# A hybrid RWKV-7 and latent-attention block: recurrence blocks in two layouts, four quadrants per product, rotary key columns in spare rows

**Profile.** The page is one execution under the profiler, slowest core; times in us unless marked ns, Lnnn a source line. Parts: engine busy times, 40 slices in busy tenths (PEclk is TensorE's granted clock), DMA queues, the critical chain, the costliest instruction groups (busy, mean ns, idle before and its releaser), DMA issues. The chain is left out here.

```text
span 1251.8 us, 24804 instructions; the slowest of 8 cores (1241.2 to 1251.8 us)
## 1 busy us (share of the span) xinstructions
PE 1136.0 (91%) x11234; PEld 647.6 (52%) x11234; DVE 532.7 (43%) x845; ACT 309.5 (25%) x595; POOL 129.6 (10%) x62
## 2 busy tenths in 40 slices
PE   4478888999999999999999679997899999999985
PEld 1234446887877777787778546533222222222221
DVE  6757653657576666666665236112011111111112
ACT  3311114233333333333332223201121111111112
POOL 0411102211111111111111320000000000000000
PEclk9777777999999999999999869898899999999999
DMA  9999965245454545454546459799699999999996
GB/s 284 309 303 343 340 221 184 94 170 177 170 178 170 183 169 193 167 195 166 174 172 189 152 194 321 276 331 336 216 303 344 345 331 342 345 332 341 341 335 236
DMA packets 47809, 312.14 MB, mean 249 GB/s; under 512 B 5332, under 2 KB 5332, under 8 KB 15448
## 3 DMA queue, kind: packets, MB, share of 16 engines
q1 hardware_dynamic: 46840, 307.94, 72.5%
q10 hardware_dynamic: 864, 2.62, 0.7%
HBM read 309.49 MB, written 1.05 MB: 248 GB/s over the span
## 5 line engine op out<-in xcount | busy, mean ns | idle before, releaser
L710 DVE CUSTOM_DVE_ANT_0 work<-work,vec 128x2048 f32<-128x2048 f32 x96 | 240.3, 2510 | 50.1 <-DMA work<-in_w_mod 49.7
L1878 DVE SCALAR_TENSOR_TENSOR ff_conved<-ff_ut,vec,ff_conved 128x64 f32<-128x64 f32 x88 | 24.5, 278 | 311.5 <-ACT ff_conved L1806 311.0
L521 POOL TENSOR_TENSOR w_lo<-w_raw,w_hi 128x1024 fp32r<-128x1024 f32 x42 | 103.9, 2476 | 490.0 <-ACT w_hi L541 490.0
L1004 PE MATMUL bank<-h_hi,w_hi 128*128 128x512 f32 x272 | 117.8, 433 | 1.7 <-DVE z L703 1.7
L1004 PE MATMUL bank<-h_hi,w_lo 128*128 128x512 f32 x272 | 117.0, 430 | 0.1
L1004 PE MATMUL bank<-h_lo,w_hi 128*128 128x512 f32 x272 | 111.0, 408 | 0.0
L958 PE MATMUL bank<-z 64*64 64x64 f32 x3072 | 99.2, 219 | 0.7
L958 PEld LDWEIGHTS bank<-z 64*64 64x64 f32 x3072 | 94.5, 136 | 5.9 <-issue 5.9
L976 PE MATMUL bank<-piece,work 128*128 128x320 f32 x128 | 54.8, 590 | 38.3 <-DVE work L716 38.3
L885 DVE TENSOR_TENSOR z<-bank,con 128x512 f32<-128x512 f32 x40 | 27.7, 692 | 137.0 <-PE bank L958 137.0
L1727 PE MATMUL bank<-stream_h,ff_h 128*64 128x512 f32 x328 | 80.7, 614 | 1.9 <-DMA stream_h<-in_w_up 1.9
(11 more groups left out here) (291 smaller groups left out, 1481.6 us busy)
## 6 DMA issues: line engine op xcount, KB each, us to landing
work<-in_w_mod SPq DMA_DIRECT2D x96, 1024.0 KB, 7.4
stream_h<-in_w_up SPq DMA_DIRECT2D x41, 1024.0 KB, 24.0
work<-in_w_up SPq DMA_DIRECT2D x33, 1024.0 KB, 21.2
work<-in_w_down SPq DMA_DIRECT2D x22, 1024.0 KB, 31.3
w_raw<-in_w_in SPq DMA_DIRECT2D x42, 512.0 KB, 6.1
stream_h<-in_w_down SPq DMA_DIRECT2D x15, 1024.0 KB, 26.1
piece<-in_pieces SPq DMA_DIRECT2D x16, 896.0 KB, 10.3
stream_ring<-in_w_up SPq DMA_DIRECT2D x14, 1024.0 KB, 22.8
```

The source lines that it names most:

```text
L521: pool.tensor_tensor(m["w_lo"][:, u % 2, :], m["w_raw"][:, u % 2, :], m["w_hi"][:, u % 2, :].bitcast(F32), ALU.subtract).then_inc(s["lo_re ...
L710: dve.tensor_tensor_reduce(buf[:, u % MSLOTS, :], buf[:, u % MSLOTS, :], silu[:], 1.0, vec(m, "b_mod", c), ALU.mult, ALU.add, accum_out=m[ ...
L1004: mm = pe.matmul((b_k if j < 2 else b_v)[:], w[:, u % 2, i * P:(i + 1) * P], h[:, k_, :], start=k_ == 0 and n % 3 == 0, stop=k_ == KD - 1 ...
L1878: dve.scalar_tensor_tensor(out=conved[:, v, j % 4, :], in0=ut[:, v, j % 4, HALO - 1:N - 1], scalar=conv(n, 4 * v + 1), in1=conved[:, v, j ...
```

**Starting point.**

| | us |
|---|---|
| median of 3 runs | 1248.69 (1245.59 to 1251.81) |
| profiled execution, its own time | 1253.62 |
| its span on the slowest core (core 7) | 1251.8 |
| spans of the eight cores | 1241.2 to 1251.8 |
| one pair, p = 0 to 6 (from 228.6 to 659.5) | 61.5 each |
| last pair, p = 7 (from 659.5 to 742) | 82.5 |
| after `stage_mix` | 510 |

**Computes.**

```python
mod = (silu_c @ w_mod[l] + b_mod[l])[:, None, :]       # 12288 columns
p = h @ w_in[l]
def step(state, inp):                                  # per head, 64 x 64 state
    r_t, w_t, k_t, v_t, kk_t, a_t = inp
    sa = jnp.einsum('bhvk,bhk->bhv', state, -kk_t)
    state = (state * w_t[:, :, None, :]
             + sa[..., None] * (kk_t * a_t)[:, :, None, :]
             + v_t[..., None] * k_t[:, :, None, :])
    y_t = jnp.einsum('bhvk,bhk->bhv', state, r_t)
    return state, y_t
q_lat, kv_lat, k_rope = jnp.split(p, [Q_LORA_RANK, Q_LORA_RANK + KV_LORA_RANK], axis=-1)
```

**Change tried.** The 16 blocks of 64x64 of a tile (8 chunks, 2 heads) now stand in one of two layouts. In the layout by head, a block's partitions say which head it is and its columns which chunk, as before. In the layout by chunk parity, the partitions say whether the chunk is even or odd, and the columns which pair of chunks and which head. `to_parity` multiplies blocks by head and writes by parity, `to_heads` the other way round. Input half and output half of the array differ for half of the products, so that four neighbouring products lie in the four quadrants. Their outputs go to regions that span two banks, one bank for each input half.

- X, MT, tq (as read), AkT, Kt, Bt, Vt, AW, TU, H are by parity; Ac, Bc, Kc, XT, GT, S by head.
- `begin` is one `to_heads` and four transpositions of 128x128 (`transposed`), which give XT directly. The unit matrix product is gone, and so are its tiles. `finish` is one product group; VectorE adds it to X (`grown`). ScalarE copies XT alone.
- The four `turn` groups of 16 products become four transpositions of 128x128 each.
- The terms of the states that don't hang on the chain are made at once for all chunks (into H), as are those of the output (into y_out); a chain step is a unit matrix times H plus GT times S. VectorE adds the last part of the output.
- The rotary key's 64 columns fill 2 x 32 columns that were zero padding in the first part, so they come out in rows 96 to 127 of lat2 and lat3; four small matmul records of a 32x32 unit matrix move them. Stage 9 has 8 units and 48 products instead of 10 and 96, shared out by `LAST_SHARE`.

```diff
+            def to_parity(reg, lhsT, rhs, start=True):
+                for group in quads():
+                    for c, h in group:
+                        out_ = blocks(reg)[HALF[c % 2], h, c // 2, :]
+                        mm = pe.matmul(out_, lhsT[HALF[h], c, :], rhs[HALF[h], c, :], start=start,
+                                       stop=start or c >= NCH - 2)
+            def to_heads(reg, lhsT, rhs):
+                for group in quads():
+                    for c, h in group:
+                        out_ = blocks(reg)[HALF[h], c % 2, c // 2, :]
+                        mm = pe.matmul(out_, block(lhsT, c, h), block(rhs, c, h), start=True, stop=True)
...
                 def begin(l):
-                    pe.matmul(b_t[:], m["unit"][:], m["eyes"][:], start=True, stop=False)
-                    each(b_t, MT, lambda c: X[:, c, :], False).then_inc(s["tp"], 1)
+                        after("xadd", l - 1, NL - 1)
+                    to_heads(r_step, MT, X).then_inc(s["tp"], 1)
+                    transposed(r_grow, flat(X)).then_inc(s["xtp"], 1)
...
             def iclr(q):
-                pe.wait_ge(s["sw_in"], q + 1)
-                pe.matmul(b_wide[:], low[q % 2][:, 3, :], lat3[:], start=True, stop=True).then_inc(s["iclr_in"], 1)
+                pe.wait_ge(s["gate_kept"], q + 1)
+                pe.wait_ge(s["ss"], q + 1)
+                pe.matmul(b_odd[:], low[q % 2][:, 3, :], lat3[:], start=True, stop=True).then_inc(s["iclr_in"], 1)
...
                 for c in range(NCH - 1):
+                    if c:
+                        fill("chain")
+                    mm = by_head(b, eye, H[:, c, :], True, c == 0)
                     if c:
                         after("st", c - 1, NCH - 1)
+                        mm = by_head(b, GT[:, c, :], S[:, c, :], False, True)
                     mm.then_inc(s["hp"], 1)
-                    fill("chain")
                 after("r2", 1, 2)
+                after("st", NCH - 2, NCH - 1)
...
+                def grown(l):
+                    after("xp", l, NL)
+                    dve.tensor_tensor(crossed(X), crossed(X), blocks(r_grow), ALU.add).then_inc(s["xadd"], 1)
...
+LAST_SHARE = {"start": 4, "first": 4, "second": 1, "solve": 2, "solved": 3, "chain": 2, "end": 0}
-UNITS_IN = 4 * KV_STAGES + 2 + KD // 2
+Q_UNITS = KD // 2
+UNITS_IN = 4 * KV_STAGES + Q_UNITS
-    pieces = np.concatenate([w[:, :1024], w[:, lo[2]:lo[3]], w[:, lo[0]:lo[1]], pad, w[:, lo[1]:lo[2]], pad,
+    pieces = np.concatenate([w[:, :1024], w[:, lo[2]:lo[3]], w[:, lo[0]:lo[1]], rope_lo, w[:, lo[1]:lo[2]], rope_hi,
```

More of the change, by code:

```diff
@@ L90 @@
 _at = 0
[L91 removed]
+for _n, _w in (("ident", P), ("ones", P), ("heads", P), ("below", CH), ("upto", NT_OWN), ("eye", CH),
                ("m1", CH), ("m2", CH), ("m4", CH), ("m8", CH), ("m16", CH), ("m32", CH), ("swap", ROPE),
@@ new lines, in pair @@
+                upto = con(m, "upto", NT_OWN)
+                dve.tensor_tensor(crossed(MT), blocks(r_grow), on_all("below"), ALU.mult).then_inc(s["mt"], 1)
+                for half, of in OF_LAST:
+                    for h in range(2):
+                        src = r_rb[half, h, 0:2 * NT_OWN].rearrange("p (x t) -> p x t", x=2)[:, :, of]
+                        dve.tensor_tensor(RB[half, :, h, of], src, over(upto[half, of], 2), ALU.mult)\
+                           .then_inc(s["rbk"], 1)
@@ L903, in pair @@
+                after("prod", 2, 3)
+                dve.tensor_tensor(crossed(AkT), blocks(r_step), on_all("below"), ALU.mult).then_inc(s["ak"], 1)
+                step(0)
+                grown(0)
                 if ahead:
@@ L1087, in fill @@
                 def fill(gap):
-                    for x in range(done[0], done[0] + SHARE[gap]):
+                    share = SHARE[gap] if ahead else LAST_SHARE[gap]
+                    for x in range(done[0], done[0] + share):
                         product(p + 2, x)
-                    done[0] += SHARE[gap]
+                    done[0] += share
                 def after(name, i=0, n=1):
@@ L1144, in pair @@
                 finish(0)
-                after("rbk")
-                turn(0, chunks(v[p % 2]))
+                turn(0, v[p % 2])
                 if ahead:
@@ L1169, in pair @@
                 after("tre", 3, 5)
-                each(b_y, AkT, lambda c: Vt[:, c, :]).then_inc(s["tr"], 1)
+                for i in range(NCH):
+                    for half in HALF:
+                        mm = pe.matmul(b_even[half, i * CH:(i + 1) * CH], AkT[half, i, :], Vt[half, i, :],
+                                       start=True, stop=True)
+                mm.then_inc(s["tr"], 1)
                 finish(4)
@@ new lines, in pair @@
+                for c, (half, of) in zip((NCH - 2, NCH - 1), OF_LAST):
+                    for h in range(2):
+                        pe.matmul(r_y1[HALF[h], c % 2, of], block(Vt, c, h), RB[half, 1, h, of], start=True, stop=False)
+                    for h in range(2):
+                        mm = pe.matmul(r_y1[HALF[h], c % 2, of], block(TU, c, h)[:, CH:P], RB[half, 0, h, of],
+                                       start=False, stop=True)
+                mm.then_inc(s["hs_made"], 1)
+                fill("chain")
```

325 lines of the change are left out of this document (186 added, 139 removed), and 4 rows, old and new, of the table names.

**After the run.** Faster: a run takes 3.6% less time than it did.

The changed kernel takes **1204.62 us** (1203.17 to 1259.87, 4 runs; the kernel before on the same chip 1250.25); the ratio is 0.964, with an interval of 0.960 to 0.968. That is some 44 us less. The forecast was 1177, 72 less: the direction came and so did the gain of the quadrants, but 28 of the 72 us did not. The longest of the four is an execution in which the chip granted TensorE a lower clock (0.87 to 0.91 on all cores), and such executions are left out of every ratio here.

A forecast was written before the change was run, and what follows sets the result against it. TensorE's issue was taken to bound middle pairs: 61.5 - 10.3 + 3.8 = 55.0, so -45.5 over seven; with -26.5 in the last pair, -72 from 1248.7 gives 1177 us. The range was 1163 to 1226.

The forecast's parts named there:

- What bounds the kernel: Middle pair: it costs the sum of what TensorE issues until another engine comes last; TensorE busy 61.45 of 61.5 us.
- The quadrants' price: Recurrence products in groups of four quadrants: 0.029 us a product instead of 0.058, 7.8 us less a middle pair.
- Rivals 1 to 3: Four quadrants gain nothing (1225, chance 0.15), can't be fed much faster (1209, 0.15), or hold each other up (near 1345, 0.07).
- TensorE's sum: Middle pair: TensorE's issued work falls by 10.3 us, 2.5 from changed counts and 7.8 from the quadrants.
- rival 2: TensorE's queue can't be fed much faster than today; a quarter of the quadrants' gain stays: 1209 us, chance 0.15.
- `iclr` 1.0 and the output 0.6: Middle pair: TensorE's new waits, 1.0 us before `iclr` for `ss`, 0.6 before the output for the last state.
- VectorE's loop, 0.75 + 0.75: Middle pair, from one `grown` to the next: TensorE waits for VectorE 0.75 us at each of levels 1 and 2.
- VectorE's total of 42 a pair: Middle pair: VectorE's busy time grows by 2 us to 42, staying below the pair's length.
- Half of one meeting a pair where it now counts: 0.7: Middle pair: a `sum_mod` meeting a GpSimd remainder takes 3.63 us instead of 2.34; half a meeting priced at 0.7.
- The last pair, waits 19.5: Last pair: waits and falling clock sum to 19.5 us beside TensorE's 36.7, so 56 us, 26.5 less.
- Rival 4: Last pair: landing, rounding and remainder take turns on two slots, 75 us; down by 7.5; time 1196, chance 0.08.
- The test I set: A pair over 60 us, or more than 6 us of idle TensorE in one, would prove the forecast wrong.

The follow-up runs named there:

- short remainders: Changed kernel with GpSimd's remainder of each weight unit after the second computed for 64 of its 1024 columns only: 1180.32 us, ratio 0.944.

**Why the forecast was right, and where it was wrong.**

- **What bounds the kernel** (TensorE's issue in a middle pair): right. Without remainders TensorE is busy for 51.6 of 54.3 us; 61.5 - 10.3 = 51.2 was forecast.
- **The quadrants' price**, 0.029 a product: right, 0.0147 a record. Rivals 1 to 3 fall with it. The number of such products was miscounted: 252 of the 346 stand in groups of four quadrants, not 268. That makes the gain 7.3 in place of 7.8, and TensorE's sum 51.7. What the earlier trace rows show in a burst, column parts that run together, held for a long block too.
- **The time came out near rival 2's 1209**, but not for its reason. The rule quoted with it (the Trainium skill, TensorE: Matmul & The Clock Gate, section Wait — 56ns, not 53.3ns?) is that starts come no nearer than about 25 ns. The measurement decides against it here: over blocks of 64 records the starts stand 15 ns apart in the mean, and 7 ns within a group of four. The long blocks of the kernel before had starts 7 ns apart too, in twos, so its trace could have told.
- **`iclr` 1.0 and the output 0.6**: measured 1.03 and 0.5.
- **VectorE's loop, 0.75 + 0.75**: 1.13 with short remainders, so 0.4 less than that. VectorE's total of 42 a pair: 46.0 measured, 39.7 with short remainders, so meetings with GpSimd take 6.3 of it.
- **"Half of one meeting a pair where it now counts: 0.7"**: this is the step of the middle pairs that failed. It measured 2.9 (medians: 56.8 with remainders, 53.9 without). In a pair that keeps its clock it is 2.1, all of it waiting; where the clock falls, 0.8 comes on top. I had counted one `sum_mod` and the chance of its meeting; but the meeting is fixed by the two programs, as ScalarE hands over the third unit just ahead of the decay sums. It comes in every pair, on another operation and at the level with the least slack. And I gave no clock loss to middle pairs, though the earlier trace rows showed one in the last pair. The rows held more than I read in them: the sum that took 3.63 ended 2.15 behind the remainder of the earlier trace rows, and alone it takes 2.34. That fits an operation that waits and then runs, and not one that is slowed.
- **The last pair, waits 19.5**: the second failure, 32 measured (68.7 - 36.7). On core 4 TensorE was busy for 46.4, so 9.7 more than the sum at full clock, where I had 4, and 22.2 went to waits, where I had 15.5. (It was busy for 20.8 us while the clock stood at the level of 1.2 GHz, of which half, 10.4, is loss: that fits the 9.7.) Single terms were near: unit 37 at 7.0 for 6, unit 36 at 2.9 for 2. The last unit's was 5.7 for 1.5, by the 6.33 of its remainder.
- **Rival 4** (loads hold the last pair, 75 us): nearer to the 68.7 than my forecast for that pair, but with another reason than the one it gave. Landing, rounding and remainder do take turns on two slots, but the time went where units stood behind conditioning loads; with these out of the way the pair takes the 56 that I forecast for it as it was.
- **What follows**: unchanged, 505 to 513.
- **The test I set** (a pair over 60, or over 6 us idle): the last pair met it, with 22 us idle. The middle pairs didn't in the median; but single ones of 58 to 63 us stand near 394 us on several cores in most of the runs. On cores 0 and 4 of the changed kernel TensorE stands there for 2.3 and 1.2 us at the products of `small` (line 1099), with nothing in the profile that releases it, and on core 0 the clock falls right behind. On both a transfer of instructions had ended 1.4 us before TensorE went on. That makes the loading of code a suspect, but no run tests it and the cause stays open.

**What to carry to other kernels.**

When one engine has covered all others for long, a cut in its work also uncovers waits that the trace of before prices at nothing. So go through the new critical loop and list, operation by operation, which other engine's work lies beside it in time: here the meeting of two engines was fixed by the order of their programs and came in every turn, not half the time. Look at a queue that issues transfers in order for what stands ahead of the urgent one; a table of three numbers was worth some 12 us of the last pair here. And a producer on two slots should run early even if its product is wanted late, since its slot is the next load's.

**What the runs showed of the hardware.**

- VectorE and GpSimd took turns, by whole operations, where VectorE's operands lay in SBUF alone. VectorE's two-operand subtraction behind a running remainder took 2.79 in place of 0.69, its one-operand scaling 1.42 in place of 0.42, and a remainder behind two running sums 6.33 in place of 2.36. The price is the rest of the other's operation and falls with its length: 1.13 for the subtraction with the remainder in quarters. The sum with an operand in PSUM kept its 0.69. The Trainium skill names this in GPSIMD Engine Reference, section 8. Key points: contention with VectorE's instructions that have two inputs in SBUF or run in a two-port mode. The trace agrees for the subtraction and the sums, which have two inputs in SBUF; the mode of the scaling shows in no row.
- Four quadrants of 64x64 took float32 products at 15 ns a record in the mean, over blocks of up to 64 records.
- The granted clock after a wait: with 2.6 us of idle TensorE in each, it fell to the level of 1.2 GHz in 37 of 56 middle pairs; with 1.55 us, after the remainder was moved, in 3 of 56. In a pair where it fell, a wait shorter by 1.1 us gave back 1.9; in a pair where it did not, 1.1.
